# Down products of three MLPs moved two chunks behind the up products, in a float32 two-block model on one core

## The edit

In each MLP the unit order and the engines' programs now run up 0, up 1, then for every later chunk c its up products, the down products of c-2 and the transposes of c; transposes of chunk 0 and 1 follow the up products of chunk 1 and 2. Chunk 1's up products go to two banks of `Y`, all others to `U`. The first chunk is no longer activated by token tile with signals of its own. The SwiGLU's last two down units run by token tile, as the other MLPs' last two did before, and the next stage's first transposes stand before the last of them. `split_moved` and `add_and_split` split one more weight unit at the end of a stage. The second half of the transposes and splits of `nB` stands between the two units of the second key projection instead of behind them.

```diff
@@ -74,14 +74,14 @@
     two = lambda *k: [(*k, 0), (*k, 1)]
     for c in range(NA):
         first += two("av", c)
-    first += two("au", 0)
-    for c in range(1, NA):
-        first += two("au", c) + two("ad", c - 1)
-    first += two("ad", NA - 1)
-    first += two("fu", 0)
-    for c in range(1, NF):
-        first += two("fu", c) + [("fd", c - 1)]
-    first += [("fd", NF - 1)]
+    first += two("au", 0) + two("au", 1)
+    for c in range(2, NA):
+        first += two("au", c) + two("ad", c - 2)
+    first += two("ad", NA - 2) + two("ad", NA - 1)
+    first += two("fu", 0) + two("fu", 1)
+    for c in range(2, NF):
+        first += two("fu", c) + [("fd", c - 2)]
+    first += [("fd", NF - 2), ("fd", NF - 1)]
     for name, c in QKVG:
         first += two(name, c)
     first += [("bo", i) for i in range(4)]
...
@@ -91,10 +91,10 @@
     for c in GATES:
         layer += two("in", NQ + c)
     layer += [("pj", i) for i in range(3)] + [("wo", i) for i in range(4)]
-    layer += two("mu", 0)
-    for c in range(1, NU):
-        layer += two("mu", c) + two("md", c - 1)
-    layer += two("md", NU - 1)
+    layer += two("mu", 0) + two("mu", 1)
+    for c in range(2, NU):
+        layer += two("mu", c) + two("md", c - 2)
+    layer += two("md", NU - 2) + two("md", NU - 1)
     return first, layer
 
 
...
@@ -329,6 +329,10 @@
 
         side = [Y[:, NT + t, :] for t in range(NT)]
 
+        def hid_banks(key):
+
+            return pair(1 if key[1] == 1 else 0)
+
         def gate_unit(b):
 
             return ("in", NQ + GATES[b // 2]), b % 2
...
@@ -587,11 +585,12 @@
                     act.activation(dest[:, 2 * g:2 * g + 2, :].rearrange("p k n -> p (k n)"), T[:, T_BANK[name, g], :],
                                    ACT.Copy).then_inc(t_split, 1)
 
-            def split_moved(name, dest, gain, before, last, l=None):
+            def split_moved(name, dest, gain, before, last, after, l=None):
 
                 ahead(before, l)
                 split_rows(name, dest, gain, l, groups=2)
                 ahead(last, l)
+                ahead(after, l)
                 split_rows(name, dest, gain, l, start=2)
 
             def gains(c):
...
@@ -607,23 +606,34 @@
 
             def hidden(key, func, norm, l=None, width=BANK):
 
-                ahead((*key, 0 if key[1] == 0 else 1), l)
+                ahead((*key, 1), l)
                 n = hid(key, l)
                 if key != ("au", 0):
                     act.wait_ge(hid_ready, n - 1)
+                act.wait_ge(unit_used, used((*key, 1), l))
                 for t in range(NT):
-                    if key[1] == 0 and t == 0:
-                        act.wait_ge(up_tile0, mlp_no(key[0], l))
-                    else:
-                        act.wait_ge(unit_used, used((*key, 1), l))
-                    last = act.activation(gu[:, t, 0:width], U[:, t, 0:width], func, scale=late(norm, t))
-                    if key[1] == 0 and t == 0:
-                        last.then_inc(act_tile0, 1)
+                    last = act.activation(gu[:, t, 0:width], hid_banks(key)[t][:, 0:width], func, scale=late(norm, t))
                 last.then_inc(hid_act, 1)
 
-            def split_hidden(key, chunks, buf, after, l=None):
-
-                ahead(after, l)
+            def mlp(name, dname, n_chunks, chunks, per, func, norm, l=None, beside=None):
+
+                width = BANK if chunks == 4 else 256
+                hidden((name, 0), func, norm, l, width)
+                if beside is not None:
+                    beside()
+                for c in range(1, n_chunks):
+                    hidden((name, c), func, norm, l, width)
+                    if c <= 2:
+                        split_hidden((name, c - 1), chunks, l)
+                    if c >= 2:
+                        for i in range(per):
+                            ahead((dname, c - 2, i) if per == 2 else (dname, c - 2), l)
+                        split_hidden((name, c), chunks, l)
+                ahead((dname, n_chunks - 2, per - 1) if per == 2 else (dname, n_chunks - 3), l)
+
+            def split_hidden(key, chunks, l=None):
+
+                buf = key[1] % 2
                 for b in range(chunks // 2):
                     k = (*key, b) if chunks == 4 else key
                     act.wait_ge(t_filled, filled(k, l))
...
@@ -690,8 +695,9 @@
 
             evac_part(QKVG[0], pair(0))
             split_rows("nB", t_hi, gains(G_B), groups=2)
+            ahead(("kv", 1, 0))
+            split_rows("nB", t_hi, gains(G_B), start=2)
             evac_part(QKVG[1], pair(1))
-            split_rows("nB", t_hi, gains(G_B), start=2)
             ahead(("bi", 0, 0))
             root("K", 2 * HEADS)
             for n in range(2, 4):
...
@@ -913,24 +917,38 @@
             def gains(c):
                 return sml[:, c:c + KC]
 
-            def wait_act(key, t, l=None):
-
-                if key[1] == 0 and t == 0:
-                    dve.wait_ge(act_tile0, mlp_no(key[0], l))
-                else:
-                    dve.wait_ge(hid_act, hid(key, l))
-
             def gated(key, other, l=None):
 
                 if key != ("au", 0):
-                    ahead((*key, 0 if key[1] == 0 else 1), l)
+                    ahead((*key, 1), l)
+                if key[1] > 0:
+                    before = (key[0], key[1] - 1)
+                    dve.wait_ge(t_filled, filled((*before, 1) if key[0] != "fu" else before, l))
+                dve.wait_ge(hid_act, hid(key, l))
                 for t in range(NT):
-                    wait_act(key, t, l)
-                    last = dve.tensor_tensor(pr[:, t, :], gu[:, t, :], other(t), ALU.mult)
+                    if key[0] == "fu":
+                        last = dve.scalar_tensor_tensor(pr[:, t, 0:256], hid_banks(key)[t][:, 256:512], late("F", t),
+                                                        gu[:, t, 0:256], ALU.mult, ALU.mult)
+                    else:
+                        last = dve.tensor_tensor(pr[:, t, :], gu[:, t, :], other(key[1], t), ALU.mult)
                 last.then_inc(hid_ready, 1)
 
-            def split_hidden(key, chunks, buf, after, l=None):
-                ahead(after, l)
+            def mlp(name, dname, n_chunks, chunks, per, other, l=None):
+
+                gated((name, 0), other, l)
+                for c in range(1, n_chunks):
+                    gated((name, c), other, l)
+                    if c <= 2:
+                        split_hidden((name, c - 1), chunks, l)
+                    if c >= 2:
+                        for i in range(per):
+                            ahead((dname, c - 2, i) if per == 2 else (dname, c - 2), l)
+                        split_hidden((name, c), chunks, l)
+                ahead((dname, n_chunks - 2, per - 1) if per == 2 else (dname, n_chunks - 3), l)
+
+            def split_hidden(key, chunks, l=None):
+
+                buf = key[1] % 2
                 for b in range(chunks // 2):
                     k = (*key, b) if chunks == 4 else key
                     dve.wait_ge(t_split, split(k, l))
...
@@ -939,7 +957,7 @@
                                       t_hi[:, sl, :].rearrange("p k n -> p (k n)").bitcast(F32),
                                       ALU.subtract).then_inc(t_done, 1)
 
-            def add_and_split(before, key, name, gain, l=None):
+            def add_and_split(before, key, after, name, gain, l=None):
 
                 ahead(before, l)
                 dve.wait_ge(y_tile, sums_no(key[0], l))
...
@@ -1031,22 +1050,13 @@
             dve.wait_ge(sp_v, A_GROUPS * NT // 2)
             dve.wait_ge(sp_a, A_GROUPS * NT // 2)
             dve.sem_inc(t_done, NT * A_GROUPS)
-            for c in range(NA):
-                gated(("au", c), lambda t: v_a[:, t, c * BANK:(c + 1) * BANK])
-                split_hidden(("au", c), 4, c % 2, ("au", 0, 1) if c == 0 else ("ad", c - 1, 1))
-            add_and_split(("ad", NA - 1, 0), ("ad", NA - 1, 1), "nF", gains(G_F))
+            mlp("au", "ad", NA, 4, 2, lambda c, t: v_a[:, t, c * BANK:(c + 1) * BANK])
+            add_and_split(("ad", NA - 1, 0), ("ad", NA - 1, 1), ("fu", 0, 0), "nF", gains(G_F))
             after_h("A")
             row_scale(h, "F")
             dve.wait_ge(rs_ready, rs_no("F"))
-            for c in range(NF):
-                ahead(("fu", c, 0 if c == 0 else 1))
-                for t in range(NT):
-                    wait_act(("fu", c), t)
-                    last = dve.scalar_tensor_tensor(pr[:, t, 0:256], U[:, t, 256:512], late("F", t), gu[:, t, 0:256],
-                                                    ALU.mult, ALU.mult)
-                last.then_inc(hid_ready, 1)
-                split_hidden(("fu", c), 2, c % 2, ("fu", 0, 1) if c == 0 else ("fd", c - 1))
-            add_and_split(("fd", NF - 2), ("fd", NF - 1), "nKV", gains(G_KV))
+            mlp("fu", "fd", NF, 2, 1, None)
+            add_and_split(("fd", NF - 2), ("fd", NF - 1), ("kv", 0, 0), "nKV", gains(G_KV))
             after_h("F")
```

(101 more changed lines are left out.)

## What the kernel has to compute

```python
def swiglu(x, w_in, w_out):                      # D_FF = 2816
    a, b = jnp.split(x @ w_in, 2, axis=-1)
    return (jax.nn.silu(a) * b) @ w_out

def mixer_a(x, w_in, v_norm_g, w_spatial, b_spatial, w_out):   # half width 3072
    uv = jax.nn.gelu(x @ w_in, approximate=False)
    u, v = jnp.split(uv, 2, axis=-1)
    v = rms_norm(v, v_norm_g)
    ...                                          # v mixed over tokens, per group
    return (u * v.reshape(B, S, A_HALF)) @ w_out

def first_block(...):
    h = h + mixer_a(rms_norm(h, a_norm_g), ...)
    h = h + swiglu(rms_norm(h, f_norm_g), f_w_in, f_w_out)
    k, v, cum_log_f = shared_kv(h, kv_norm_g, kv_w, kv_b_f, k_norm_g)
    h = h + mixer_b(rms_norm(h, b_norm_g), k, v, cum_log_f, ...)
    h = h + moe_swiglu(...)

def hybrid_layer(x, ...):                        # twice
    ...
    hm = rms_norm_2(x, g_mlp)
    x = x + jnp.square(jax.nn.relu(hm @ w_up)) @ w_down        # width 4096
```

## Where the time went without the edit

| | |
|---|---|
| time, median of 3 | 2553.43 us (2552.85 to 2558.58) |
| profiled execution, its own time | 2554.51 us |
| its span | 2552.7 us |
| TensorE matmul busy | 2431.2 us (95%) |
| VectorE, ScalarE busy | 1707.9 us (67%), 1421.2 us (56%) |
| mean granted TensorE clock | 0.979 of full speed |
| chain of work that ended last | TensorE 88%, VectorE 6%, ScalarE 3% |
| split of one unit: ScalarE copy, VectorE subtraction | 1918 ns, 2290 ns |

### One profiled run, no edit

One profiled execution on the slowest core, in us unless ns is written; L12 is line 12 of the kernel. 1 busy time (PEld: TensorE's weight loads), 2 busy tenths in 40 slices (PEclk: granted clock), 3 DMA queues, 4 the chain that ended last, 5 costly groups with the idle time before them and its releaser, 6 DMA issues.

```text
span 2552.7 us, 29441 instructions
## 1 busy us (share of the span) xinstructions
PE 2431.2 (95%) x11422; PEld 2000.5 (78%) x11422; DVE 1707.9 (67%) x1501; ACT 1421.2 (56%) x1353; POOL 8.7 (0%) x12
## 2 busy tenths in 40 slices
PE   7999999999899999999999999989989999998998
PEld 5688787688687878787878787867877888786787
DVE  5555554753788888888888888866455556636555
ACT  4444433443577777767676777655644444553443
POOL 1000000000000000000000000000000000000000
PEclk9999999999899999999999999999999999998999
DMA  6354554423598988888898988845324555433552
GB/s 244 126 188 168 192 184 165 149 99 140 203 355 331 348 336 343 336 344 345 343 346 343 345 344 335 344 181 198 118 97 173 182 189 181 169 115 122 180 189 108
DMA packets 81538, 587.17 MB, mean 230 GB/s; under 512 B 9169, under 2 KB 9169, under 8 KB 10801
## 3 DMA queue, kind: packets, MB, share of 16 engines
q1 hardware_dynamic: 80736, 582.39, 61.1%
q0 software_dynamic: 720, 3.64, 0.4%
HBM read 584.94 MB, written 1.05 MB: 230 GB/s over the span
## 4 chain that ended last, share of the span: by engine, by line
PE 88%; DVE 6%; ACT 3%; issue 2%; DMA 1%; DVEq 0%; SPq 0%; ACTq 0%
PE U L1396 14%; PE U L1397 13%; PE U L1398 13%; PE Y L1396 13%; PE Y L1398 12%; PE Y L1397 12%; PE Y L1618 1%; DVE w_lo L855 1%; PE Y L1747 1%; PE T L1645 1%; ACT w_hi L753 1%; PE T L1546 1%; PE T L1823 1%; ACT w_hi L553 1%; DVE xr L866 1%
## 5 line engine op out<-in xcount | busy, mean ns | idle before, releaser
L855 DVE TENSOR_TENSOR w_lo<-raw,w_hi 128x2048 fp32r<-128x2048 f32 x215 | 491.6, 2290 | 306.3 <-ACT w_hi L553 306.2
L1396 PE MATMUL U<-w_hi,x_hi 128*128 128x512 f32 x1584 | 625.7, 395 | 15.8 <-DVE x_lo L899 9.8
L1397 PE MATMUL U<-w_hi,x_lo 128*128 128x512 f32 x1584 | 620.8, 392 | 0.0
L1398 PE MATMUL U<-w_lo,x_hi 128*128 128x512 f32 x1584 | 620.5, 392 | 0.0
L553 ACT ACTIVATE w_hi<-raw 128x2048 fp32r<-128x2048 f32 x215 | 411.6, 1918 | 339.7 <-PE Y L1398 208.2
L1223 DVE TENSOR_TENSOR w_lo<-arena,w_hi 128x2048 fp32r<-128x2048 f32 x192 | 438.2, 2292 | 102.9 <-ACT w_hi L753 102.9
L753 ACT ACTIVATE w_hi<-arena 128x2048 fp32r<-128x2048 f32 x192 | 367.1, 1917 | 121.7 <-PE Y L1398 67.6
L1396 PE MATMUL Y<-w_hi,t_hi 128*128 128x512 f32 x1000 | 400.9, 401 | 16.0 <-DVE t_lo L1243 14.6
L1398 PE MATMUL Y<-w_lo,t_hi 128*128 128x512 f32 x1000 | 393.7, 394 | 0.0
L1397 PE MATMUL Y<-w_hi,t_lo 128*128 128x512 f32 x1000 | 392.6, 393 | 0.0
L1396 PEld LDWEIGHTS U<-w_hi,x_hi 128*128 128x128 f32 x1584 | 300.0, 189 | 83.3 <-issue 10.0
(11 more groups left out here) (215 smaller groups left out, 1778.9 us busy)
## 6 DMA issues: line engine op xcount, KB each, us to landing
arena<-in_w_expert SPq DMA_DIRECT2D x192, 1024.0 KB, 4.9
raw<-in_w_expert SPq DMA_DIRECT2D x144, 1024.0 KB, 4.8
raw<-in_w_layer SPq DMA_DIRECT2D x126, 1024.0 KB, 4.8
raw<-in_w_first SPq DMA_DIRECT2D x89, 1024.0 KB, 4.9
arena<-in_mem SPq DMA_DIRECT2D x2, 1024.0 KB, 5.2
arena<-in_gv POOLq DMA_DIRECT2D x1, 1536.0 KB, 13.1
h<-in_x SPq DMA_DIRECT2D x1, 1024.0 KB, 5.2
out<-xr SPq DMA_DIRECT2D x2, 512.0 KB, 2.6
```

What stands on the lines that cost most here:

```text
L855: dve.tensor_tensor(w_lo[:, s, :], raw[:, s, :], w_hi[:, s, :].bitcast(F32), ALU.subtract).then_inc(lo_ready, 1)
L1396: pe.matmul(acc, a_hi, b_hi, start=first, stop=False)
L1397: pe.matmul(acc, a_lo, b_hi, start=False, stop=False)
L1398: return pe.matmul(acc, a_hi, b_lo, start=False, stop=last)
```

## Forecast, written ahead of the run

TensorE was taken to bound the kernel, with gains only at stage edges: 10.7 - 1 + 6 + 2, about 17.5 us, all on TensorE's path, giving 2536 us, range 2530 to 2545.

## On the chip

| | before | after |
|---|---|---|
| time, median | 2553.14 us (2552.19 to 2558.58, 4 runs) | 2528.73 us (2526.44 to 2532.41, 4 runs) |
| time of the profiled execution | 2554.51 us | 2526.44 us |
| its span | 2552.7 us | 2524.7 us |
| TensorE busy | 2431.2 us | 2419.3 us |
| mean granted clock | 0.979 | 0.984 |

What follows compares the result with a forecast made beforehand.

Steps and rivals of the forecast that it cites:

- Nothing to win inside an MLP: Between 285 and 420 us, inside the SwiGLU, TensorE is busy all 135.0 us, so later down products win nothing mid-MLP.
- The starts of the SwiGLU and the hybrid MLPs: Waits of chunk 0's transposes vanish behind chunk 1's up products: 3.3 plus twice 3.7, or 10.7 us gained.
- The gMLP's start: Its wait stays: 2.1 and 0.8 us become about 2.1 plus 2.3 us; charged as 1 us lost.
- The edge from the SwiGLU to the query projections: Waits of 2.0 us (x_lo), 1.9 us (w_lo) and 3.7 us (t_lo) get hidden; 6 of 7.6 us counted.
- The clock: Between SwiGLU and key projections it is 0.93 over 50 us, 3.5 us lost; about 2 us come back.
- The way to end slower: Four stages start up 1 before its second unit is split, 4.2 us lost each, lower clock: about 2562 us; slower 0.02.

## Review

### Why the direction was right and the gain too small

The change made the kernel 24.4 us faster, 2553.14 to 2528.73 us, because TensorE no longer waits at the starts of the SwiGLU and the two hybrid MLPs and on the way from the SwiGLU to the query projections, and because it then also keeps the upper clock there. In the profiles the SwiGLU with the projections behind it and the two hybrid MLPs are 27.3 us shorter: 18.4 us of TensorE's idle time are gone, and its matmuls take 8.9 us less. (That pair differs by 28.0 us in all, more than the medians.) The prediction had 17.5 us, 15.7 of them waits and 2 clock (rounded), and gave 2530 us as its lower end.

- **Nothing to win inside an MLP: held.** Chunks of the SwiGLU start 16.8 us apart before, after, and with the edges put back but the lag kept. That last kernel took 2549.63 us where the kernel before took 2554.90 in the same session, and what it kept lies at the edges: two waits of 1.5 and 1.9 us around the SwiGLU's end are hidden, and the hybrid MLPs' are 3.0 us in place of 3.7.
- **The starts of the SwiGLU and the hybrid MLPs, 10.7 us of waits: held.** All three waits, 3.3 and twice 3.7 us, are gone; chunk 1's up products cover them. With only these starts put back the kernel took 2544.14 us, and the three stages grew by 11.8 us.
- **The gMLP's start, a loss of 1 us: the mechanism held, the stage is 0.1 us longer.** By the prediction's own figures, waits of 2.1 and 0.8 us that become 2.1 plus 2.3, the loss is 1.5 us and not 1. VectorE's program still gates chunk 0 before it subtracts the unit that up 1 needs, and the prediction's 2.1 + 2.3 us became one wait of 4.3. The kernel after, VectorE and TensorE in order of time (start, duration, engine, line, then the wait in brackets):

```profile
117.26 1.29 DVE L933 TENSOR_TENSOR pr<-gu,arena 128x512 f32<-128x512 f32 x2 [0.73 <-ACT arena L681]
118.47 4.49 DVE L859 TENSOR_TENSOR w_lo<-raw,w_hi 128x2048 fp32r<-128x2048 f32 x2
120.81 0.50 PE L1405 MATMUL Y<-w_hi,x_hi 128*128 128x512 f32 x1 [4.29 <-DVE w_lo L859]
```

  TensorE's idle time rose by 1.4 us there (3.99 to 5.39), and its busy time fell by 1.3 us (143.22 to 141.93) at a mean clock of 0.99 in place of 0.98. That the stage came out level is luck of the clock: from 117 to 130 us, around that wait, the mean clock was 0.87 in the changed kernel, and 0.74 in the kernel before and in three of the four kernels in which a part of the change was undone, whose gMLP waits the same 4.3 us.
- **The edge from the SwiGLU to the query projections, 6 of 7.6 us of waits: a little small.** The 2.0, 1.9 and 3.7 us all went. With the second half of the transposes of the query projections' rows alone put back the stage took 5.35 us more (a 3.7 us wait and 1.7 us of clock); with the SwiGLU's end alone put back 2.22 us more (2.0 + 1.7 us, less a 1.4 us wait that whole units, two chunks behind, hide).
- **The clock, about 2 us: the term that failed.** It was read from the mean of one 50 us stretch, 0.93, which ends before the last of three half-clock stretches, and only part of the loss was booked as gain. TensorE's three waits there each had 3.4 us at 0.50 behind them, so three times 1.7, 5.1 us, came back. At the hybrid MLPs' starts the clock was not looked at, though each 3.7 us wait had such a stretch too: 3.4 us more. Waits of 18.3 us (10.7 + 7.6) and 8.5 us of clock are 26.8, beside 27.3 in the profiles. By the medians the clock's part is about 7 us (24.4 less 18.4 of waits, plus 1.4 for the gMLP's longer wait), still over three times the 2 us of the sum.
- **The way to end slower, up 1 waiting for its second unit in all four stages: did not happen.** Behind their norms the SwiGLU and the hybrid MLPs show no wait for a split weight; only the gMLP waits for its first unit.

On the half clock: in the projections every put-back wait (3.7 and 2.0 us) brought a stretch at 0.50 right behind it, also when both were put back together, and without waits there was none. Elsewhere it is no rule. A 3.3 us wait at the SwiGLU's start had none in the kernel before and one in both kernels where it was put back; waits of 3.0 us at the hybrid MLPs' starts had none in either. The wait of 1.4 or 1.5 us at the SwiGLU's end had none. The clearest case is code that the change does not touch: the mixture of experts has eight waits of 1.82 us, alike in every kernel. Two of them in the kernel before, the wait in brackets, then the stretch right behind each:

```profile
1173.24 0.49 PE L1396 MATMUL Y<-w_hi,t_hi 128*128 128x512 f32 x1 [1.82 <-DVE t_lo L1243]
1556.75 0.50 PE L1396 MATMUL Y<-w_hi,t_hi 128*128 128x512 f32 x1 [1.82 <-DVE t_lo L1243]
```

```profile
1173.30:1176.70 3.40, 3.40 (x15) 2.83 (x16) 2.78 (x2) 1.98 (x4) 0.00 (x0) 1.00 1.00 407
1557.00:1560.40 3.40, 3.40 (x9) 2.64 (x9) 2.97 (x3) 1.37 (x3) 0.00 (x0) 0.51 1.02 419
```

Of the eight, five had a stretch in the kernel before and four in the changed one; in the four kernels with a part undone they were five (the query rows' transposes), six (the SwiGLU's end), seven (the starts) and seven (all three). So without the wait there is no stretch at the edges that the change cleared, but which wait gets one is not settled by its length, and its cause stays open. That five of the six waits which the change removed had one in the kernel before is known from one profile.

The Trainium skill, page "TensorE: Matmul & The Clock Gate", section Terms, puts the cost of a slow clock at the slow time multiplied by the share of pulses withheld. The trace agrees: 10.2 us at 0.50 in the projections would cost 5.1 us by it, and the stage's busy time fell by 5.3. The same page, Part 1, says of the warm-up at a kernel's start that the number of slow matmuls changes from run to run of one kernel. No run here shows that, as each kernel has one profile; what these show is the like of it in mid-kernel, where four to seven of the same eight waits had a slow stretch from kernel to kernel.

### What to carry to other kernels

Where the middle of a stage keeps the bounding engine fully busy, a deeper pipeline pays only at the edges: list that engine's waits at each start and end, and put independent work of the same engine (here the second chunk's up products, the other token tile) in front of each. Price a wait together with the granted clock just behind it, stretch by stretch and at every edge, since a mean over a longer window hides where the loss is and can cut it off. Give the clock's part a range: here equal waits had a slow stretch or none. Check for each start whether the work moved forward needs an operand that another engine prepares only after the step that is being hidden, as in the gMLP.

### What the runs showed of the hardware that was not expected

A TensorE wait of 2.0 us was followed by 3.4 us at half clock, so that it cost 3.7 us, and so were some of the eight waits of 1.82 us in the mixture of experts, four to seven by kernel; waits of 3.0 and 3.3 us elsewhere were followed by none. In the three stages the clock gave back 8.9 us beside 18.4 us of idle time, about half as much again.
